# The second gate's sums on PE, and the work around the feed-forward part reordered

## What was changed

The second gate's four pieces are read by PE, with the condition's columns as weights, into one bank of PSUM (`sums(2, q)`), one after every third step of the gate-and-up loop; each waits until the next feed-forward piece has landed too. VectorE adds the bias, and two matmuls with a selector spread the result over the partitions. The pieces stand two to six places earlier in the stream. Only the first and the last feed-forward piece come in several transfers (two and three). The last 8 tiles of the second half are summed apart from the first 14, and the gated sums of the first half and of those 14 are taken ahead of the last piece's `w_lo`. ScalarE issues the first store. The final gain is spread by one full-precision matmul per half in the loop, not by two ahead of it. In the attention part the latent query products come before the rotated ones, ScalarE alone copies the turned probabilities, GpSimd takes the pooling windows of all groups at once, and the last pool projection, the mixer products, the scores and the `w_hi` and `w_lo` of the first pieces change places.

```diff
--- before.py
+++ after.py
...
-STREAM += GU[:6] + MODS[GT2_][:1] + GU[6:14] + MODS[GT2_][1:2] + GU[14:] + MODS[GT2_][2:3] + DOWN[:4] + MODS[GT2_][3:] + DOWN[4:]
+STREAM += GU[:4] + MODS[GT2_][:1] + GU[4:10] + MODS[GT2_][1:2] + GU[10:16] + MODS[GT2_][2:3] + GU[16:] + MODS[GT2_][3:] + DOWN
...
-READER = ["dve" if k == "ada" and i // 4 in (SC2, GT1_, GT2_) else "pe" for k, i in STREAM]
+READER = ["dve" if k == "ada" and i // 4 in (SC2, GT1_) else "pe" for k, i in STREAM]
...
-QUARTERED = len(FFN) - 4
+LAST = len(FFN) - 1
+APART = FT - 8
...
-    return 2 if n < QUARTERED else 4
+    return 4 if n == LAST else 2
...
-    KRT_BANK = (4, 7)
-    SUM_BANK = (7, 4)
+    KRT_BANK = (0, 1)
+    SUM_BANK = (7, 4, 7)
...
-            if STREAM[i] not in FFN[QUARTERED:]:
+            if STREAM[i] in (FFN[0], FFN[LAST]):
+                first = STREAM[i] == FFN[0]
+                for q, there in enumerate(first_in if first else late_in):
+                    cols = (slice(0, 1024), slice(1024, 2048) if first else slice(1024, 1536), slice(1536, 2048))[q]
+                    sp.dma_start(RING[:, i % SLOTS, cols], stream[i, :, cols]).then_inc(there, 16)
...
+            else:
                 sp.dma_start(RING[:, i % SLOTS], stream[i]).then_inc(ring_in[i % SLOTS], 16)
-            else:
-                for cols, there, _ in parts_of(FFN.index(STREAM[i])):
-                    sp.dma_start(RING[:, i % SLOTS, cols], stream[i, :, cols]).then_inc(there, 16)
...
-            if STREAM[i] == ("wo", WO_ORDER[0]):
+            if STREAM[i] == ("ada", 4 * GT1_):
...
-            if STREAM[i] == ("ada", 4 * GT2_):
+            if STREAM[i] == ("ada", 4 * GT2_ + 3):
                 sp.wait_ge(S["bias_zero"], 2)
-                sp.dma_start(SUMG[1][0:1], b_gates[1:2]).then_inc(S["bg_in"], 16)
+                for hf in range(2):
+                    sp.dma_start(BIAS[64 * hf:64 * hf + 1], b_gates[1:2, half(hf)]).then_inc(S["bg_in"], 16)
+            if STREAM[i] == ("gu", 5):
+                sp.wait_ge(S["wo_done"], 3)
+                sp.dma_start(GROW[0:1], g_final).then_inc(S["gfin_in"], 16)
...
-                sp.wait_ge(S["ql_done"], 1)
-                sp.dma_start(GROW[0:1], g_final).then_inc(S["gfin_in"], 16)
...
-        for hf in range(2):
-            sp.wait_ge(S["fin_dve" if hf else "fin_act"], 1)
-            sp.dma_start(out[:, half(hf)], XO[:, half(hf)]).then_inc(S["out_done"], 16)
+        sp.wait_ge(S["fin_dve"], 1)
+        sp.dma_start(out[:, half(1)], XO[:, half(1)]).then_inc(S["out_done"], 16)
...
+        then(pool.tensor_tensor(WIN[0][:, :, 1:], U[:, :, 1:], U[:, :, 0:OWNW - 1], ALU.add))
+        for s in range(1, GROUPS):
+            n, src, dst = 2 ** s, sums[s - 1], sums[s]
+            then(pool.tensor_tensor(dst[:, s:, 2 * n - 1:], src[:, s:, 2 * n - 1:], src[:, s:, n - 1:OWNW - n], ALU.add))
...
-            src, dst = U[:, g], WIN[:, 0]
-            for s in range(g + 1):
-                n = 2 ** s
-                then(pool.tensor_tensor(dst[:, 2 * n - 1:], src[:, 2 * n - 1:], src[:, n - 1:OWNW - n], ALU.add))
...
+        pool.tensor_scalar(ONESR[:], ONES[:], 1.0, 0.0, ALU.mult, ALU.add).then_inc(S["onesr_ready"], 1)
...
-        pool_in_out(1)
...
+        act.wait_ge(S["ql_done"], 1)
+        act.wait_ge(S["mask_ready"], 2)
+        act.activation(QL[HI][:].rearrange("p h n -> p (h n)"), PS[:, 6, :], ACT.Copy).then_inc(S["ql_ready"], 1)
...
+        pool_in_out(1)
...
-            act.wait_ge(S["p_T"], 2 * h + 1)
-            act.activation(PT[:, h, 0:4].rearrange("p t n -> p (t n)"), PS[:, 4, :], ACT.Copy).then_inc(S["pt_act"], 1)
+            act.wait_ge(S["p_T"], h + 1)
+            act.activation(PT[:, h].rearrange("p t n -> p (t n)"), PS[:, 4:6, :].rearrange("p a n -> p (a n)"), ACT.Copy).then_inc(S["pt_act"], 1)
...
-        gate_high(0)
-        w_hi(0, slice(0, 1))
+        gate_high()
...
         gate_out(1, GT1[:, half(1)])
-        w_hi(0, slice(1, 2))
...
-        w_hi(1, slice(0, 1))
+        w_hi(0, slice(0, 1))
...
+        w_hi(0, slice(1, 2))
...
-            if j == 1:
+            if j == 6:
...
-            if n == 2 * NCH + 6:
-                gate_high(1)
+            if n == LAST - 1:
+                gate_out(2, GT2[:, half(0)])
+                gate_out(3, GT2[:, half(1)])
             w_hi(n)
-        gate_out(2, GT2[:, half(0)])
-        gate_out(3, GT2[:, half(1)])
...
+        act.wait_ge(S["fin_act"], 1)
+        act.dma_start(out[:, half(0)], XO[:, half(0)]).then_inc(S["out_done"], 16)
...
-        def turned(h):
-            dve.wait_ge(S["p_T"], 2 * h + 2)
-            dve.tensor_copy(PT[:, h, 4:8].rearrange("p t n -> p (t n)"), PS[:, 5, :]).then_inc(S["pt_dve"], 1)
...
-        mod_sums(2)
+        mod_sums(1)
         row_max(0)
-        mod_sums(1)
         row_max(1)
         inverse_sum(0)
-        turned(0)
         mod_sums(1)
         row_max(2)
         inverse_sum(1)
         mod_sums(1)
         latent_out(0)
-        turned(1)
-        mod_sums(2)
+        mod_sums(1)
         row_max(3)
         inverse_sum(2)
+        mod_sums(1)
         latent_out(1)
-        turned(2)
         inverse_sum(3)
         mod_sums(3)
         latent_out(2)
-        turned(3)
-        mod_sums(3)
+        mod_sums(4)
         latent_out(3)
-        mod_sums(3)
+        mod_sums(4)
...
-        w_lo(0, slice(0, 1))
...
-        w_lo(0, slice(1, 2))
...
+        w_lo(0, slice(0, 1))
...
+        w_lo(0, slice(1, 2))
...
-            if j in (0, 4, 8, 10):
-                mod_sums(2)
         a_lo(NCH - 1)
         for n in range(2 * NCH + 4, len(FFN)):
+            if n == LAST:
+                dve.wait_ge(S["down_done"], 1)
+                dve.wait_ge(S["gate_out"], 3)
+                gated_sum(half(0), PS[:, 0, :], X).then_inc(S["xo_ready"], 1)
+                dve.wait_ge(*used("down", (FT + APART - 1) // 4))
+                dve.wait_ge(S["gate_out"], 4)
+                gated_sum(half(1), PS[:, 1, :], X)
             w_lo(n)
-            if n == 2 * NCH + 6:
-                gate_low(1)
-        def gated_sum(cols, product, onto):
-            then(dve.tensor_tensor(GATED[:, cols], product, GT2[:, cols], ALU.mult))
-            return dve.tensor_tensor(XO[:, cols], onto[:, cols], GATED[:, cols], ALU.add)
-        for z, cols in enumerate(THREE):
-            if z == 1:
-                dve.wait_ge(S["down_done"], 2)
-                dve.wait_ge(S["gate_out"], 4)
-                then(gated_sum(half(1), PS[:, 1, :], X))
-            dve.wait_ge(S["down_done"], z + 1 + (z > 0))
-            dve.wait_ge(S["gate_out"], 3)
-            gated_sum(cols, DOWN_OUT[z], XO if z else X).then_inc(S["xo_ready"], 1)
+            if n == 2 * NCH + 4:
+                dve.wait_ge(*used("ada", 4 * GT2_ + 3))
+                dve.wait_ge(S["bg_in"], 48)
+                dve.tensor_tensor(EV[:], PS[:, SUM_BANK[2], :], BIAS[:], ALU.add).then_inc(S["ev_ready"], 1)
+        for z in (1, 2):
+            dve.wait_ge(S["down_done"], z + 1)
+            gated_sum(THREE[z], DOWN_OUT[z], XO).then_inc(S["xo_ready"], 1)
...
-            w = arrived(PIECE["ada", 4 * (SH1, SH2)[i] + q]).rearrange("p (a n) -> p a n", a=2)
+            w = arrived(PIECE["ada", 4 * (SH1, SH2, GT2_)[i] + q]).rearrange("p (a n) -> p a n", a=2)
...
-                pe.wait_ge(*((S["sc_read"], 1), (S["pt_act"], HEADS))[i])
+                pe.wait_ge(*((S["sc_read"], 1), (S["pt_act"], HEADS), (S["h2_lo"], 3))[i])
...
+        def second_gate(hf):
+            pe.wait_ge(S["ev_ready"], 3)
+            pe.wait_ge(S["a_ready"], NCH)
+            pe.matmul(PS[:, GATE_BANK[2 + hf], :], SELB[:, hf, :], EV[:], start=True, stop=True).then_inc(S["gate_done"], 1)
...
+        pe.wait_ge(S["shift_ready"], 1)
+        pe.wait_ge(S["qn_ready"], 1)
+        for h in range(HEADS):
+            ins = pe.matmul(PS[:, 6, tok(h)], WUK[:, h], QN[:, h], start=True, stop=True)
+        ins.then_inc(S["ql_done"], 1)
...
+        pool_inputs(3)
...
+        scores(3)
         up_values(0)
-        scores(3)
         values(1)
         inverse_sums(1)
         turn(2)
+        pool_mix()
         up_values(1)
-        pool_mix()
         values(2)
         inverse_sums(2)
         turn(3)
+        mix_out(0)
         up_values(2)
-        mix_out(0)
...
-            pe.wait_ge(S["gain_split"], 1)
+            pe.wait_ge(S["gfin_in"], 16)
             pe.wait_ge(S["x1_ready"], 3)
             for hf in range(2):
-                for z, part in enumerate(GAIN):
-                    ins = pe.matmul(PS[:, hf, :], ONESR[0:1, :], part[0:1, half(hf)], start=(z == 0), stop=(z == 1))
+                ins = pe.matmul(PS[:, hf, :], ONES[0:1, :], GROW[0:1, half(hf)], start=True, stop=True)
             ins.then_inc(S["gfin_done"], 1)
-        final_gain()
-        shift_columns(1)
...
+            if k == 4:
+                shift_columns(1)
...
+            if j in (1, 4, 7, 10):
+                arrived(PIECE[FFN[2 * j + 2]])
+                sums(2, j // 3)
```

(150 more changed lines are left out.)

51 lines of the change are left out of this document (22 added, 29 removed).

## The computation

```python
def rmsnorm(x, g):
    y = x * lax.rsqrt(jnp.mean(x * x, axis=-1, keepdims=True) + EPS)
    return y * g

def reference(x, c, positions, w_ada, b_ada, g_mix, w_in, ..., w_o, g_ffn, w_gate, w_up, w_down, g_final):
    c_act = jax.nn.silu(c)
    mod = (c_act @ w_ada[0] + b_ada[0])[:, None, :]               # (1024) @ (1024, 6144)
    sh1, sc1, gt1, sh2, sc2, gt2 = jnp.split(mod, 6, axis=-1)
    h = rmsnorm(x, g_mix[0]) * (1.0 + sc1) + sh1
    proj = h @ w_in[0]                                            # q 256, kv 128, rope 64, pool 512 columns
    y_mla = mla_mixer(...)                                        # 4 heads, chunk-causal, 1024 keys
    y_pool = pool_mixer(...)                                      # trailing means over 2, 4, 8, 16 tokens
    x = x + gt1 * (jnp.concatenate([y_mla, y_pool], axis=-1) @ w_o[0])
    h = rmsnorm(x, g_ffn[0]) * (1.0 + sc2) + sh2
    ff = (jax.nn.silu(h @ w_gate[0]) * (h @ w_up[0])) @ w_down[0] # 1024 -> 2816 -> 1024
    x = x + gt2 * ff
    return rmsnorm(x, g_final)                                    # (1, 1024, 1024) float32
```

## Where the time went without the edit

| | |
|---|---|
| median of 3 runs | 242.91 us (242.61 to 243.2) |
| the profiled execution: time, span | 242.69 us, 240.9 us |
| PE, PE weight load busy | 209.6 us (87%), 166.3 us (69%) |
| VectorE, ScalarE, GpSimd busy | 189.8 us (79%), 128.5 us (53%), 30.8 us (13%) |
| moved | 74.52 MB, mean 309 GB/s over the span |
| chain that ended last | DMA 40%, PE 28%, DVE 15%, SPq 8% |

### Profiler output for the unedited kernel

One profiled execution on the slowest core, in us unless ns is written; L12 is line 12 of the kernel. 1 busy time (PEld: TensorE's weight loads), 2 busy tenths in 40 slices (PEclk: granted clock), 3 DMA queues, 4 the chain that ended last, 5 costly groups with the idle time before them and its releaser, 6 DMA issues.

```text
span 240.9 us, 3166 instructions; the slowest of 8 cores (238.3 to 240.9 us)
## 1 busy us (share of the span) xinstructions
PE 209.6 (87%) x1138; PEld 166.3 (69%) x1138; DVE 189.8 (79%) x293; ACT 128.5 (53%) x218; POOL 30.8 (13%) x53
## 2 busy tenths in 40 slices
PE   7589999889978978499999989999999779899840
PEld 7358889379966877376486868887876558677640
DVE  3473776577979878965779999999888888879692
ACT  2036330045482626005779996856767378496742
POOL 5000000012139866000100000000000000000022
PEclk9799999999999999999999999999999958999995
DMA  6999999999999999999999999999999999999402
GB/s 127 307 326 347 339 346 337 340 335 353 336 336 336 339 327 316 326 332 333 354 335 357 337 344 341 351 347 333 329 305 346 348 337 333 341 246 296 165 0 87
DMA packets 12702, 74.52 MB, mean 309 GB/s; under 512 B 1415, under 2 KB 1543, under 8 KB 4494
## 3 DMA queue, kind: packets, MB, share of 16 engines
q1 hardware_dynamic: 12686, 74.31, 92.6%
HBM read 73.78 MB, written 0.52 MB: 308 GB/s over the span
## 4 chain that ended last, share of the span: by engine, by line
DMA 40%; PE 28%; DVE 15%; SPq 8%; issue 3%; ACT 3%; POOL 0%; DVEq 0%; ACTq 0%
DMA RING<-in_stream 28%; DMA WPL<-in_w_pool 12%; PE PS L1325 9%; DVE RINGLO L896 7%; PE PS L1252 6%; PE PS L1382 6%; SPq L293 5%; DVE SUMG L795 4%; PE PS L1017 2%; SPq L296 2%; DVE GATED L985 1%; SPq L304 1%; DVE RING L790 1%; PE PS L1025 1%; DVE XO L986 1%
## 5 line engine op out<-in xcount | busy, mean ns | idle before, releaser
L896 DVE TENSOR_TENSOR RINGLO<-RING,RINGHI 128x1024 fp32r<-128x1024 f32 (+1 forms) x74 | 78.3, 1106 | 11.0 <-ACT RINGHI L560 11.0
L560 ACT ACTIVATE RINGHI<-RING 128x1024 fp32r<-128x1024 f32 (+1 forms) x74 | 67.9, 963 | 27.2 <-DMA RING<-in_stream 26.2
L1325 PE MATMUL PS<-RINGLO,H2THI 128*128 128x512 f32 x80 | 32.3, 404 | 1.9 <-DVE RINGLO L896 1.8
L1325 PE MATMUL PS<-RINGHI,H2TLO 128*128 128x512 f32 x80 | 31.3, 391 | 0.0
L1325 PE MATMUL PS<-RINGHI,H2THI 128*128 128x512 f32 x80 | 31.2, 390 | 0.0
L1063 PE MATMUL PS<-WKVS,XT 128*128 128x192 f32 x128 | 23.6, 333 | 0.1
L1063 PEld LDWEIGHTS PS<-WKVS,XT 128*128 128x128 f32 x128 | 20.5, 190 | 3.8 <-issue 2.9
L795 DVE SCALAR_TENSOR_TENSOR SUMG<-RING,CS,SUMG 128x1024 f32<-128x1024 f32 x16 | 22.6, 1413 | 0.5
L1382 PE MATMUL PS<-RINGLO,ATHI 128*128 128x512 f32 x42 | 18.3, 436 | 3.4 <-DVE RINGLO L896 1.9
L1325 PEld LDWEIGHTS PS<-RINGLO,H2THI 128*128 128x128 f32 x80 | 15.0, 188 | 6.3 <-DVE RINGLO L896 1.9
L423 POOL TENSOR_TENSOR XG<-XO,GFIN 128x512 f32<-128x512 f32 x2 | 2.5, 1264 | 116.1 <-DVE XO L986 116.1
(11 more groups left out here) (245 smaller groups left out, 360.2 us busy)
## 6 DMA issues: line engine op xcount, KB each, us to landing
RING<-in_stream SPq DMA_DIRECT2D x55, 1024.0 KB, 18.2
XT<-in_x_t SPq DMA_DIRECT2D x4, 1024.0 KB, 19.7
RING<-in_stream SPq DMA_DIRECT2D x16, 256.0 KB, 17.1
WPI<-in_w_pin SPq DMA_DIRECT2D x2, 1024.0 KB, 15.8
WO<-in_w_o SPq DMA_DIRECT2D x2, 1024.0 KB, 20.3
WQ<-in_w_q SPq DMA_DIRECT2D x1, 1024.0 KB, 35.1
WKV<-in_w_kv SPq DMA_DIRECT2D x1, 768.0 KB, 9.3
WUQ<-in_w_uq SPq DMA_DIRECT2D x1, 768.0 KB, 17.4
```

Of the source, the lines that this page charges most:

```text
L560: act.activation(RINGHI[:, n % HI_SLOTS, cols], RING[:, PIECE[FFN[n]] % SLOTS, cols], ACT.Copy).then_inc(S["w_hi"], 1)
L896: dve.tensor_tensor(RINGLO[:, slot, cols], RING[:, slot, cols], RINGHI[:, n % HI_SLOTS, cols].bitcast(F32), ALU.subtract).then_inc(S["w_lo ...
L1325: ins = pe.matmul(PS[:, GU_BANK[j % 3], :], H2T[a][:, 4 * kh + k], w[b][:, k], start=(kh == 0 and k == 0 and z == 0), stop=(kh == 1 and k ...
```

## Measured

The edit cost 0.89% of the run time.

The changed kernel took 245.45 us (244.71 to 245.77, 5 runs), the kernel before beside it 242.95 us: a ratio of 1.0089 with the interval 1.0056 to 1.0123, so it is slower. The profiled execution took 244.71 us, its slowest core spans 242.7 us.

The account below looks back on a forecast made before the run. The prediction took the transfers, the weight stream, to bound the kernel for most of its length. It summed 242.9 - 3.0 (stream) - 3.4 (end) = 236.5 us, with PE's added work paid by an earlier feed-forward start; range 234.0 to 240.0 us.

Parts of the forecast that it names:

- the two gains: Stream and end of the kernel: weights landing earlier, 3.0 us, and a shorter time after the last landing, 3.4 us.
- 3.4 us of gain: After the last landing: gated sums of 2.0 and about 1.4 us move ahead, first half gets its own output queue.
- the hold: Gate-and-up loop: gate products wait for the next feed-forward piece; claimed to cost little, a couple of microseconds in the slower case.
- The stream: End of the weight stream: fewer transfers and VectorE freed of the second gate; 3 us of a possible 4 us won.
- An earlier feed-forward part: Start of the feed-forward part: less work ahead and reordered attention let PE start a few microseconds earlier, paying for added work.
- PE's added work: Second gate's products on PE: 16 matmuls add 1.5 to 3.6 us, mostly where PE waits for the next piece's split.
- Its lower figure: Gate's products on PE: the 1.5 us end of the range, from 32 such matmuls starting within 3.0 us.
- the second gate's full-precision matmuls: Gate matmuls on PE in full precision: claimed to add perhaps 2 us.
- The way named for a slower time: PE, not the stream, sets the end: 5.5 us added work plus holding outweigh the shorter tail; about 244 us, slower 0.05.
- largest term: After the last landing: two gated sums moved ahead and the first half's own output queue, 3.4 us saved.

## Review

### Why the prediction was wrong

**The main cause: PE's own work and VectorE's order now set the end, not the stream, so neither of the two gains came.** The prediction said that two gated sums go ahead of the last piece and shorten the time after its landing by 3.4 us. They do go ahead, but they stand in VectorE's order between the splits of the last two pieces (a split is VectorE's part in preparing a piece, behind ScalarE's rounding), and PE needs the last split for its last products. Where PE is not behind, it waits for that split: when the changed kernel was run again on another chip, for 1.2 to 1.8 us on the four cores of the die that had 0.96 to 1.00 of the clock. With these two sums left out no core waited, and the undisturbed cores (of dies with all four above 0.93 of the clock) took a mean of 238.8 us instead of 241.1 us; with the whole old end put back they took 240.1 us, close to the 239.8 us of the kernel before there. The new end alone, put on the kernel before, took 241.1 us instead of 239.9 us. So near full clock the new end costs about 1 us where 3.4 us of gain were counted.

**On the slowest core of the measured execution the limit was PE itself.** Its chain stays on PE from 131.0 to 235.5 us without a wait, at a mean granted clock of 0.88. There the gated sums did not hold PE up: VectorE began the last split at 230.90 us, 3.2 us after ScalarE had rounded the piece, and PE still had earlier products to do. From the start of PE's last matmul to the end of the span the time fell from 9.4 us to 7.1 us, but that matmul started 4.1 us later, because PE had more to do in the gate-and-up loop (below). So in this execution the kernel is as long as PE's own work at that clock, and what was saved at the end did not make up for it. On a chip where nearly all cores were above 0.94, four variants that kept the new end (the gate's products cut to 2 columns, its fourth piece later, the gate back on VectorE, the hold taken away) took 1.0040 to 1.0063 of the kernel before.

**The stream.** That the weights would land about 3 us earlier was right on the slowest core: before, ScalarE waited until 227.1 us for the last piece; after, it rounds the last two pieces from 223.66 us on without such a wait. The transfer that landed at 227.0 us was not quite the last, as the prediction read it: 82 and 14 GB/s were moved in the two microseconds behind it, and in the changed kernel the last traffic, 8 GB/s, is at 225 to 226 us. The step from there to 3 us of time was wrong: the prediction let the stream set the end, and the microseconds went to the sums and to PE's backlog.

**An earlier feed-forward part.** The prediction counted on PE starting it a few microseconds earlier to pay for the gate's products. On the slowest core it did not: the loop's second pair of pieces began at 130.8 us, and at 131.0 us before. On the cores with a clock above 0.95 it did: the second pair began at 124.7 us (median) when the changed kernel was run again, and at 130.7 us before. But the first down block began at 197.3 us, and at 194.0 us before. PE only waited longer for the stream, and all four gate pieces now land ahead of the down pieces instead of three. With the fourth put back behind four down pieces and the gated sums left out, the down part began at 193.7 us, but the undisturbed cores took 238.7 us, against 238.8 us with the sums left out alone. So the earlier start did not pay for anything here; the reordered attention was not tried by itself.

**PE's added work.** The prediction put the gate's products at 1.5 to 3.6 us, mostly where PE waits. Its lower figure halves the 3.0 us of 32 rows, but 16 matmuls of the source are 32 rows of the trace: such rows went from 32 to 64. Where nearly all cores were above 0.94 of the clock they are not what costs: cut to 2 of 512 columns, the kernel still took 1.0063 of the kernel before. On the slowest core of the profiled execution they did not lie in waits. There the loop had 4.4 us of gate products and 1.9 us of the final gain in the chain and became 6.0 us longer; the second gate's full-precision matmuls, put at 2 us, took 1.7 us of the chain behind it (rows of the chain after; line, matmuls and weight loads):

```profile
137.01 1.19 PE PS L1018 x8
138.21 6.52 PE PS L1327 x24
...
158.03 1.91 PE PS L1297 x4
159.94 7.28 PE PS L1327 x24
...
199.17 0.99 PE PS L1018 x8
```

**The way named for a slower time** was that PE sets the end if the feed-forward part starts no earlier, with 5.5 us of added work and a hold, about 244 us. On the slowest core this is what happened, and its figure was near the 245.45 us. But there the tail did get shorter, by 2.3 us, and a lower clock, which the prediction did not name, had its part, so the near figure is in part luck. The hold was not shown to cost anything: without it the kernel took 1.0040 (1.0014 to 1.0065) of the kernel before. A chance of 0.05 for slower was far too low for a sum whose largest term had not been followed through VectorE's order.

**What stays open.** Whether the fuller PE itself draws the lower clock of the slowest cores was not tried apart from it, so how the 2.5 us divide between added products and clock is not shown. The run without the two sums and that of the new end alone have only 8 undisturbed cores each, and the cores of one kernel differ by 2 to 5 us among themselves.

### What to carry to other kernels

Work that is moved ahead of a late arrival shortens the end only if its engine is idle there and no other engine is behind; if that engine also prepares the arrival, look in its own order at what now stands in front of the preparation, and at which other engine that work waits for. Where a stream paces a stage, an earlier start and fewer gaps come back as waits. The order of the pieces moved the start of the down part (194.6 instead of 196.2 us) but not the end. If undoing four parts of a change one by one leaves the loss in place, look next at what all of them kept. Before a wait on one engine is called the cause, look whether the next engine waited for it: on the slowest core here it did not.

### What the runs showed of the hardware that was not expected

In the kernel before, core 7 was granted 1.00 from 127 to 190 us with PE busy for 60.69 of 63 us; in the changed kernel it was granted 0.88, with PE busy for all 63.00 us (third to last column). Which of the two follows from the other is not shown:

```profile
127.00:190.00 63.00, 63.00 (x264) 47.90 (x263) 50.40 (x56) 44.82 (x59) 0.00 (x0) 0.88 1.00 343
```

When the changed kernel was run again, two cores of a die were held at 0.81 from 60 to 160 us, while the next core of that die had 1.00 from 60 to 80 us; PE was about equally busy on both (first core 2, then core 0):

```profile
60.00:80.00 20.00, 19.88 (x121) 18.34 (x121) 14.45 (x37) 8.93 (x18) 8.11 (x16) 0.81 1.00 342
```

```profile
60.00:80.00 20.00, 19.57 (x136) 17.56 (x134) 16.61 (x39) 11.32 (x20) 11.18 (x18) 1.00 0.98 338
```

The Trainium skill (TensorE: Matmul & The Clock Gate, Seeing it yourself) states that a peak-current limit can take a whole die to 13/16 of the full clock, 81.2%. The trace agrees with the level, 0.81; it does not agree with the whole die, since cores 0 and 1 had 1.00 in this stretch. From 210 to 230 us it was the other way round: cores 0 and 1 had 0.81, cores 2 and 3 had 1.00.
